# An encoder layer on one core: convolution taps, modulation steps and one load placed elsewhere around the q, k and v sweep

### What is the reference?

```python
mod = silu(c) @ ada_w + ada_b                    # six vectors: shift, scale, gate, twice
h = rms_norm(x, norm_mix) * (1 + scale1) + shift1
q, k, v, u = split(h @ w_in, [512, 640, 768])    # 8 q heads, 2 k and v heads of 64; u has 1024 columns
q = apply_rope(rms_norm(q), cos, sin); k = apply_rope(rms_norm(k), cos, sin)
attn_out = softmax(q @ k.T / 8) @ v
val, gate = split(u, 2)
a = val * sigmoid(gate)
y = depthwise_conv(a, conv_w, width=31) + conv_b # 512 channels
conv_out = silu(layer_norm(y, ln_g, ln_b))
x = x + gate1 * (concat([attn_out, conv_out]) @ w_out)
h2 = rms_norm(x, norm_ffn) * (1 + scale2) + shift2
x = x + gate2 * expert_choice_ffn(h2, w_router, w_gate, w_up, w_down)   # 16 experts
```

### What does the change do?

- The fourth pair's load of x (`load_x(4)`) is queued before the last weight block of the second set instead of behind it.
- More taps are run in the first sweep. In the second, the first two tiles get more, from the third on none is run before `sum_q`, and the last tile gets none.
- The second span's centring is done in the last tile, between `recip_q` and `rotate_cos`; its mean and variance stand around the turns of the last two tiles.
- The third set's weight blocks 0 to 3 are loaded during the second sweep, into other places; their four steps follow the projections of tiles 6, 7 and 9. Steps 4 to 7 stay behind the gate rows.
- The third span's first tap moves from ScalarE, ahead of attention, to VectorE in attention (`AHEAD = 0`), and the second span's first tap is earlier in ScalarE's list.
- The wait for the second span's root stands before the second scores instead of the first weighing.

```diff
-    ada2_at = [Z1, Z1 + 8192] + [Z1 + 32768 + 8192 * i for i in range(KC - 2)]
+    ada2_at = [Z2 + 24576, Z2 + 32768, Z1, Z1 + 8192] + [Z1 + 32768 + 8192 * i for i in range(KC - 4)]
...
-    sq_c = [put(f"sq_c{i}", [P, CC, SPANS[i][1]], F32, o) for i, o in enumerate((Z2 + 32768, Z1 + 20480, Z1 + 45056))]
+    sq_c = [put(f"sq_c{i}", [P, CC, SPANS[i][1]], F32, o) for i, o in enumerate((None, Z1 + 20480, Z1 + 45056)) if i]
+    sq_c = [a_t[:, :, A_SAMPLE:A_SAMPLE + SS_TOK]] + sq_c
...
-        STAT_BANK = (((3, 0, SS_TOK),), ((6, 0, FIRST),), ((4, 0, 512), (5, 512, SP_TOK - FIRST)))
+        STAT_BANK = (((3, 0, SS_TOK),), ((3, 0, FIRST),), ((4, 0, 512), (5, 512, SP_TOK - FIRST)))
...
             load_ada1(6)
+            load_x(4)
             load_ada1(7)
-            load_x(4)
...
+            sp.wait_ge(qkv_ready, 2 * 4)
+            load_ada2(0)
+            load_ada2(1)
             sp.wait_ge(h_kept, 32)
             sp.wait_ge(qkv_ready, 2 * 6)
             for i, h in enumerate((h_hi, h_lo)):
                 sp.dma_start(h[SECOND_SLOT[NPAIR - 1]][:, :, :].bitcast(F32), h_kept_s[i]).then_inc(h_kept, 16)
-            for k in range(KC):
-                if k == 0:
-                    sp.wait_ge(qkv_ready, 2 * NT - 4)
-                if k == 2:
-                    sp.wait_ge(qkv_ready, 2 * NT)
-                sp.dma_start(ada2[k][:, :], ada_view[k, :, ada_cols(2)]).then_inc(ada_loaded[k // 2], 16)
+            sp.wait_ge(qkv_ready, 2 * 8)
+            load_ada2(2)
+            load_ada2(3)
+            sp.wait_ge(qkv_ready, 2 * NT)
+            for k in range(4, KC):
+                load_ada2(k)
...
-            for q in range(NT - 2, NT):
-                for i in range(2):
-                    high_out(q, i)
+            for i in range(2):
+                high_out(NT - 2, i)
+            squares(1)
+            for i in range(2):
+                high_out(NT - 1, i)
             for n in range(4):
                 gate_row_out(n)
-            act.wait_ge(u_gated, CC * NPAIR)
-            first_tap(2)
-            squares(1)
+            root(1)
             copy_rows(2)
-            root(1)
...
                 if q == 6:
                     variance(0)
+                    mod_step(2, 0, ada2[0], 3)
+                if q == 7:
+                    mod_step(2, 1, ada2[1], 3)
+                if q == NT - 1:
+                    mod_step(2, 2, ada2[2], 3)
+                    mod_step(2, 3, ada2[3], 3)
+            pe.wait_ge(root_ready, 1)
+            mean(1)
             for i in range(2):
                 turn_q(NT - 2, i)
-            for k in range(2):
-                mod_step(2, k, ada2[k], 3)
+            variance(1)
             for i in range(2):
                 turn_q(NT - 1, i)
             pe.wait_ge(qkv_copied, NT)
             for n in range(4):
                 gate_row(n)
-            for k in range(2, 6):
+            for k in range(4, KC):
                 mod_step(2, k, ada2[k], 3)
-            mean(1)
-            for k in range(6, KC):
-                mod_step(2, k, ada2[k], 3)
-            variance(1)
...
-                if s == 0 and pair == 0:
-                    pe.wait_ge(root_ready, 2)
...
             mod_turn(2, 7)
+            pe.wait_ge(root_ready, 2)
             scores(1)
...
-            run(2 * EARLY - 8)
             gate_u(0, 2)
+            run(2)
             gate_u(0, 3)
+            run(2 * EARLY - 10)
...
-                a = (9, 4, 11, 5, 2, 4, 5, 2, 3) if p < NPAIR - 2 else (9, 3, 9, 5, 2, 3, 4, 2, 1)
+                a = ((9, 8, 13, 5, 2, 8, 5, 2, 3), (9, 8, 12, 5, 2, 7, 4, 2, 2), (8, 2, 10, 3, 2, 4, 4, 1, 3))[p - 1]
...
-            run(8)
+            run(9)
...
-            TILE_TAPS = ((3, 3, 3), (3, 3, 3), (1, 2, 1), (2, 3, 1), (2, 3, 1), (2, 3, 1), (2, 3, 1), (2, 3, 1), (2, 3, 1), (2, 3, 0))
+            TILE_TAPS = [(12, 4, 4), (3, 4, 3), (0, 3, 1)] + 5 * [(0, 4, 2)] + [(0, 3, 2), (0, 0, 0)]
...
                 run(TILE_TAPS[q][1])
+                if q == NT - 1:
+                    assert taps_made[0] >= len(early_taps)
+                    centre(1)
                 rotate_cos(q)
...
             low_out(NT - 2, 1)
-            run(2)
             for i in range(2):
                 low_out(NT - 1, i)
-            run(len(early_taps) - taps_made[0])
-            centre(1)
...
-            AHEAD = 1
+            AHEAD = 0
```

More of the change, by code:

```diff
@@ L554, in _, with load_ada2 @@
             sp.dma_start(w_qkv[:, FIRST_QKV:KC, :], w_view[:, FIRST_QKV:KC, 0:NQKV]).then_inc(wqkv_loaded[1], 16)
+            def load_ada2(k):
+                sp.dma_start(ada2[k][:, :], ada_view[k, :, ada_cols(2)]).then_inc(ada_loaded[k // 2], 16)
+            sp.wait_ge(qkv_ready, 2 * 4)
+            load_ada2(0)
+            load_ada2(1)
             sp.wait_ge(h_kept, 32)
@@ L884, in _ @@
             for p in range(1, NPAIR):
+                if p == NPAIR - 2:
+                    act.wait_ge(u_gated, CC * p)
+                    first_tap(1)
                 if p + 1 < NPAIR:
@@ L888, in _ @@
                 sigmoid(p, 0)
-                if p == NPAIR - 2:
-                    act.wait_ge(u_gated, CC * p)
-                    first_tap(1)
                 sigmoid(p, 1)
@@ L1373, in _ @@
             pe.wait_ge(gate_rows_copied, 4)
-            pe.wait_ge(root_ready, 1)
             def scores(n):
@@ L1832, in tap @@
                 else:
-                    dve.wait_ge(conv_done[s], CC if s and k == 1 else tap_at[s][c, k - 1] + 1)
+                    dve.wait_ge(conv_done[s], CC if s == 1 and k == 1 else tap_at[s][c, k - 1] + 1)
                     dve.scalar_tensor_tensor(out=c_t[s][:, c, :], in0=a_t[:, c, bass.ds(k + o, n)], scalar=taps[:, c, bass.ds(k, 1)],
@@ L1948, in _ @@
             low_out(NT - 2, 1)
-            run(2)
             for i in range(2):
                 low_out(NT - 1, i)
-            run(len(early_taps) - taps_made[0])
-            centre(1)
-            AHEAD = 1
+            dve.wait_ge(rotated, NT)
+            AHEAD = 0
             def maximum(n, h, nk):
```

### What did one profiled run look like?

The page is one execution under the profiler, slowest core; times in us unless marked ns, Lnnn a source line. Parts: engine busy times, 40 slices in busy tenths (PEclk is TensorE's granted clock), DMA queues, the critical chain, the costliest instruction groups (busy, mean ns, idle before and its releaser), DMA issues.

```text
span 1490.6 us, 28087 instructions
## 1 busy us (share of the span) xinstructions
PE 1389.1 (93%) x10481; PEld 1080.0 (72%) x10481; DVE 1107.1 (74%) x1571; ACT 860.5 (58%) x1456; POOL 193.3 (13%) x201
## 2 busy tenths in 40 slices
PE   3999999799988999994899999999999999999996
PEld 1988987458877877772577777777777777777774
DVE  1776878879977984449687787877878778777874
ACT  2745345467778773224566567656666566665671
POOL 0000022200000001210101221112111221012200
PEclk9899999799999999996899999999999999999998
DMA  9622201500020012237788988889888988889851
GB/s 365 240 85 86 86 1 70 214 3 2 2 114 1 2 43 99 103 124 282 288 264 286 315 285 292 294 277 314 297 277 295 307 286 294 285 288 312 285 185 18
DMA packets 114311, 285.57 MB, mean 192 GB/s; under 512 B 10693, under 2 KB 16937, under 8 KB 110664
## 3 DMA queue, kind: packets, MB, share of 16 engines
q1 hardware_dynamic: 106568, 263.73, 50.3%
q0 software_dynamic: 7680, 20.98, 5.9%
HBM read 261.61 MB, written 23.07 MB: 191 GB/s over the span
## 4 chain that ended last, share of the span: by engine, by line
PE 78%; DVE 11%; ACT 4%; POOL 2%; DMA 2%; issue 2%; SPq 0%; DVEq 0%; ACTq 0%; POOLq 0%
PE banks L1577 13%; PE banks L1582 12%; PE banks L1578 12%; PE banks L1602 12%; PE banks L1458 5%; PE banks L1272 5%; PE banks L1386 4%; PE banks L1413 4%; DVE c_t L1834 3%; PE banks L1396 3%; POOL rot L672 1%; ACT qk L857 1%; DMA ada<-in_ada_w 1%; PE banks L1635 1%; PE banks L1188 1%
## 5 line engine op out<-in xcount | busy, mean ns | idle before, releaser
L2196 DVE TENSOR_TENSOR low<-raw,high 128x1024 fp32r<-128x1024 f32 x384 | 447.7, 1218 | 1.0
L1092 ACT ACTIVATE high<-raw 128x1024 fp32r<-128x1024 f32 x384 | 380.6, 1052 | 8.8 <-issue 8.1
L1834 DVE SCALAR_TENSOR_TENSOR c_t<-a_t,taps,c_t 128x256 f32<-128x256 f32 (+2 forms) x360 | 217.6, 659 | 0.3
L1577 PE MATMUL banks<-high,x_hi 128*128 128x512 f32 x512 | 208.4, 407 | 0.0
L1578 PE MATMUL banks<-high,x_lo 128*128 128x512 f32 x512 | 200.0, 391 | 0.0
L1582 PE MATMUL banks<-low,x_hi 128*128 128x512 f32 x512 | 158.4, 390 | 1.1 <-DVE low L2196 1.1
L1577 PEld LDWEIGHTS banks<-high,x_hi 128*128 128x128 f32 x512 | 96.1, 188 | 32.8 <-issue 13.6
L1602 PE MATMUL banks<-raw,xs_t 128*32 128x256 f32 x2048 | 118.6, 384 | 0.0
L1582 PEld LDWEIGHTS banks<-low,x_hi 128*128 128x128 f32 x512 | 96.0, 188 | 22.5 <-DVE low L2196 1.5
L1578 PEld LDWEIGHTS banks<-high,x_lo 128*128 128x128 f32 x512 | 96.3, 188 | 17.4
L1959 DVE TENSOR_REDUCE negmax<-banks 128x1 f32<-128x1024 f32 (+1 forms) x80 | 84.0, 1055 | 30.4 <-PE banks L1386 30.2
(11 more groups left out here) (262 smaller groups left out, 2668.5 us busy)
## 6 DMA issues: line engine op xcount, KB each, us to landing
raw<-in_w_gate SPq DMA_DIRECT2D x128, 512.0 KB, 4.6
raw<-in_w_up SPq DMA_DIRECT2D x128, 512.0 KB, 6.3
raw<-in_w_down SPq DMA_DIRECT2D x64, 1024.0 KB, 5.1
ada<-in_ada_w SPq DMA_DIRECT2D x24, 1024.0 KB, 7.9
x_in<-in_x_prompt SPq DMA_DIRECT2D x4, 1024.0 KB, 7.8
w_out_sb<-in_w_out SPq DMA_DIRECT2D x1, 4096.0 KB, 13.9
x_again<-in_x_prompt SPq DMA_DIRECT2D x4, 1024.0 KB, 5.8
out_prompt<-x SPq DMA_DIRECT2D x8, 512.0 KB, 2.6
```

Of the source, the lines that this page charges most:

```text
L1092: act.activation(high[c % RING][:, :], raw[ph][:, k, :], ACT.Copy).then_inc(hi_ready, 1)
L1577: pe.matmul(bank(b + h), s_hi_k, w_high[:, half], start=(k == 0), stop=False)
L1834: dve.scalar_tensor_tensor(out=c_t[s][:, c, :], in0=a_t[:, c, bass.ds(k + o, n)], scalar=taps[:, c, bass.ds(k, 1)], in1=c_t[s][:, c, :], o ...
L2196: dve.tensor_tensor(low[ph][:, k, :], raw[ph][:, k, :], high[c % RING][:, :].bitcast(F32), ALU.subtract).then_inc(lo_ready, 1)
```

### What were the times without the change?

| what | us |
| --- | --- |
| median of 3 runs | 1491.78 |
| the profiled execution: its own time | 1492.39 |
| the profiled execution: its span | 1490.6 |
| TensorE busy in the span | 1389.1 (93%) |
| VectorE busy | 1107.1 (74%) |
| ScalarE busy | 860.5 (58%) |
| GpSimd busy | 193.3 (13%) |

### What happened to the run time?

New time over old: 0.9885, so faster.

The kernel takes 1474.99 us (median of 4 runs, 1473.52 to 1475.41), against 1491.88 us for the kernel before (median of 4 runs): a ratio of 0.9885, with a 95% interval of 0.9868 to 0.9902. The profiled execution took 1474.96 us, its span is 1473.2 us, 17.4 us shorter than the one of before.

What follows compares the result with a forecast made beforehand. Ahead of attention, it took TensorE to pace the u stage, a VectorE, ScalarE and GpSimd loop the sweep's tiles, and the second span's taps and statistics the tail. 3.5 + 4 + 8.5 = 16 us gave 1476 us, range 1468 to 1483.

Steps and rivals of the forecast that it cites:

- The three places where the time would come from: Ahead of attention: the projection of u, the sweep over q, k and v, and its tail; 3.5, 4 and 8.5 us.
- The first sweep: 3.5 us predicted: Projection of u: with the fourth pair's load of x queued earlier, most of 3.6 us of TensorE's lost time goes.
- The step that the late rows of the fourth pair hold TensorE: Projection of u: rows of x arrive 6.92 us after their load, queued behind a weight block; TensorE busy 33.74 of 37.30 us.
- The sweep of q, k and v: 4 us net predicted: Ten tiles of q, k, v: about 7 us gained by moving taps, about 3 lost to modulation steps.
- two taps ahead of the sum of squares: In the tile-closing loop of VectorE, ScalarE and GpSimd; moving them gives at most 1.15 us in six or seven tiles.
- the 3 us taken back: Sweep of q, k, v: three third-set modulation steps and their bias in TensorE's stream cost about 3 us.
- The tail: 8.5 us predicted: Behind the sweep: second span's taps and statistics, 14.3 us holding attention back, run beside the last two tiles; largest term.
- The price of a step, 1.87 us: Tail: each of four modulation steps left behind the last tiles takes 1.87 us at the slow clock seen there.
- The four first taps of the third span: Attention: the last span's four first taps, moved to VectorE, should fit in its gaps.
- The way to a slower kernel: Sweep: modulation steps waiting for loads hold later projections at three places, some 6 us each; 1496 us; slower 0.03.

### Why was the prediction right, and which terms were off?

The kernel takes 1474.99 us after 1491.88; 1476 us was predicted, with 1468 to 1483. The three places where the time would come from were right, and so was the direction. The sum came within 1 us partly by luck: of its three terms two were too small by 3.4 and 2.6 us, one was too large by 3.1 us, and they made up for each other.

**Main cause.** The time came from TensorE waiting less ahead of attention: 6.9 us in the first sweep, 6.6 in the sweep of q, k and v, 5.4 in its tail, together 18.9 us sooner at the first scores, of which 1.5 us were lost behind them. Over the whole span TensorE is idle for 87.9 us instead of 101.5, 13.6 us less; the other 3.8 us are busy time, 1385.3 us instead of 1389.1 for the same 10481 instructions. Put back alone, the place of one load lengthened its stage by 4.9 us, the place of one gating by 1.3 us (up to 2.9), the place of two taps a tile by 3.7 us, the taps and statistics of the second span by 4.5 us in sweep and tail, and the place of four modulation steps by 4.1 us. These make 18.5 us; since they were not all put back in one kernel, the sum is arithmetic, not a run, and two of its items differ from what the same parts gained, as told below.

**The first sweep: 3.5 us predicted, 6.9 measured.** The step that the late rows of the fourth pair hold TensorE was right. Its size was taken as the idle time alone, 3.6 us; between the two kernels the stretch became 4.1 us shorter. With the load put back behind the weight block it was 4.8 us longer, of which only 2.8 us were idle time: behind a wait the engine also ran at the lower clock, 0.96 on average over that stretch. The other 2.8 us were not foreseen. Six taps stood ahead of the first pair's third gating, and TensorE waited for it; the second pair's projection of u came 1.4 us later for that, and its first 96 matmuls took 13.15 us where they now take 11.74, 1.4 us more. With the gating put back alone the wait of 2.4 us came back and the slow matmuls did not. The trace of the kernel before had shown both:

```profile
67.78 0.55 PE L1272 MATMUL banks<-h_hi,wu_hi 128*128 128x256 f32 x1 [2.39 <-DVE a_t L1816]
...
68.77 0.41 PE L1272 MATMUL banks<-h_lo,wu_hi 128*128 128x256 f32 x1
```

**The sweep of q, k and v: 4 us net predicted, 6.6 measured.** The prediction took two taps ahead of the sum of squares for part of the loop that closes a tile, and that was right: back ahead of the sum they made a tile 10.8 us long again, and the last sum came 3.7 us later. The saving is 0.75 us a tile, not 1.15: the second tap now runs beside GpSimd's rotation, which takes 3.5 us instead of 3.2. The last two tiles take 9.8 and 9.4 us, since more taps were run in the first sweep and fewer are left for them; with the old number there the sweep was 0.9 us longer. Another 1.2 us of the 6.6 were gained in the first four tiles, and no run put that part back. The step that failed is the 3 us taken back for three modulation steps and their bias in TensorE's list. With all four early steps taken out the sweep lasted 100.0 us, as with them. Before the change TensorE was idle for 1.4 us of a 10.83 us tile; two of the steps and the bias, 2.8 us in all, now lie in such waits, and the other two stand behind the last projection, ahead of a wait of 5.6 us.

**The tail: 8.5 us predicted, 5.4 measured.** The prediction said that the taps and statistics of the second span held attention back, and that was right: with them behind the sweep again the tail was 3.6 us longer. It took them to run wholly beside the last two tiles, with gate rows and four steps left behind, 5 to 6 us given back of 14.3. That step failed. Gate rows and steps do end the tail, 1.98 and 3.57 us, but the variance doesn't run beside the tiles: it stands ahead of the last turn in TensorE's list. The squares wait in ScalarE's list behind the scaling of the last tile's q and k and the copies of the tile before, so TensorE stands still for 5.6 us; then the variance takes 4.65 us where it took 2.85 before, and the last tile is turned behind it. The price of a step, 1.87 us, was misread too: it belongs to a step ahead of the last turn. Of these, four would have been 7.5 us, more than the whole term. Behind the gate rows the trace of the kernel before already had four in 3.64 us, at a granted clock of 1.00 there:

```profile
302.09 3.64 PE L1188 MATMUL banks<-ada,silu_pad 128*32 128x512 f32 x32
```

**The four first taps of the third span**, moved from ScalarE into VectorE's list of attention, were expected to fit in its gaps. No run put them back; in the trace they cost nothing that can be seen: the first scores lead the kernel before by 18.9 us, a weighing 97 us further on, at the end of the long steps (411.6 against 392.2 us), by 19.4 us, and the third span's mean starts right behind TensorE's own work. What attention lost came later, with another granted clock there, told below.

**The way to a slower kernel** that was named, modulation steps that wait for their loads in the sweep and hold TensorE's later projections, did not come about: no projection waited for a modulation block, and in the whole sweep TensorE's projections waited 0.2 us for anything.

### What carries over to other kernels?

A work list that is walked in order makes the place of an instruction part of its price. Look for the loop that closes a stage, take out of it what has slack, and put that where the engine waits anyway; small steps of a busy engine belong where it is idle for a microsecond or two: four of them, 0.9 us each, cost nothing there and 4.1 us at the end of the stage. Of a wait on TensorE, count the slow matmuls that may follow it too; and when a wait is moved, see what then stands in line behind it.

### What did the runs show of the hardware that was not expected?

**VectorE and GpSimd slow each other.** GpSimd's rotation in the kernel after, in three tiles with two, one and no taps of VectorE beside it:

```profile
229.21 3.49 POOL L680 TENSOR_TENSOR rot<-qk,rope_s 128x256 f32<-128x256 f32 x4 [6.61 <-ACT qk L865]
...
259.43 3.17 POOL L680 TENSOR_TENSOR rot<-qk,rope_s 128x256 f32<-128x256 f32 x4 [6.60 <-ACT qk L865]
269.20 2.84 POOL L680 TENSOR_TENSOR rot<-qk,rope_s 128x256 f32<-128x256 f32 x4 [6.60 <-ACT qk L865]
```

Each tap adds about 0.3 us. The taps pay as well: two of them take 1.84 us there and 1.15 us where GpSimd rests. The Trainium skill, GPSIMD Engine Reference, section Key points, says that GpSimd shares its SBUF interfaces with VectorE and contends with instructions that have two SBUF inputs; a tap has two, and the trace agrees.

**The clock of TensorE falls behind some waits and not behind others of the same length.** Behind 2.39 us without work the kernel before ran its next matmuls 0.21 us apart (0.41 us each), and the granted clock of the 7.2 us from 67.8 us on is 0.78; with the gating put back, 2.41 us without work were followed at once by matmuls 0.12 us apart (0.28 us each), and the clock of the same 7.2 us is 1.00. In both kernels TensorE had run at the full clock in the 5 us ahead of the wait. The Trainium skill, TensorE: Matmul & The Clock Gate, Part 1, says that the engine's clock is halved from 2.4 to 1.2 GHz when it has been idle, and that the number of slow matmuls varies from run to run. The traces agree with the halving: starts 0.21 and 0.12 us apart. The two waits lie in two kernels with one trace each, so no run here shows that it varies between runs of one.

**The same instructions of attention take 222.1 to 225.6 us in the six traces.** What differs in the traces is the granted clock in the short steps on the sample rows. The busy times of the stretch that begins 108 us behind the first scores (stretch, length, busy us of TensorE, its weight loads, VectorE, ScalarE and GpSimd, granted clock, DMA share, GB/s), in the kernel after and, below it, in the one with the load of x put back:

```profile
403.50:411.50 8.00, 6.71 (x52) 5.42 (x54) 3.76 (x12) 5.54 (x26) 0.00 (x0) 0.79 0.81 309
```

```profile
407.90:415.90 8.00, 6.50 (x65) 5.22 (x66) 3.93 (x13) 6.44 (x28) 0.00 (x0) 1.00 0.80 314
```

The granted clock is 0.79 in one and 1.00 in the other, and attention takes 224.0 and 222.1 us. In the same stretch of the other four it is 0.79 with the gating or the two taps put back (224.1 and 223.8 us) and 0.57 with the statistics or the four steps put back (225.6 and 225.5 us). Why the clock falls in one and not in the other is open; no run here was made for it. By these numbers a gain of 1 to 2 us that a change makes ahead of such steps can be lost or doubled there.
